# Expert weights in one ring of eight double places, with the expert loops unrolled by four

## The diff under test

The eight double places become one ring: transfer n of a stage goes into place n mod 8, where places 0 to 5 lie in the slot ring and 6 and 7 in the arena. Each transfer waits for the use of the one eight before it. Four experts have 24 transfers, three times round the ring, so the loops of all engines are unrolled by four instead of two, and each place has one semaphore. On the other engines the index arithmetic follows (u % 2 where two buffers alternate). The first weights of the dense stage after stage 1 wait for what the ring places hold last.

```diff
-            def moe1_chunk(group, d):
-                sp.dma_start(chunk_ap(moe1_at, d), moe1_source(group, d)).then_inc(part_full[1][d], 16)
-
-            def moe1_spare(group, d):
-                sp.dma_start(spare[d], moe1_source(group, d)).then_inc(spare_full[1][d], 16)
+            def moe1_chunk(group, u, d):
+                p = (u * CHUNKS + d) % PLACES
+                sp.dma_start(place_ap(moe1_at, p), moe1_source(group, d)).then_inc(place_full[1][p], 16)
...
+            def moe1_next(it, u, d):
+                before = u * CHUNKS + d - PLACES
+                used1(before % CHUNKS, it * UNROLL + before // CHUNKS + 1)
+                moe1_chunk(it * UNROLL + u, u, d)
...
-            with eng.Fori(0, E // GROUP[n] // 2) as it:
-                for u in range(2):
-                    g = it * 2 + u
+            with eng.Fori(0, E // GROUP[n] // UNROLL) as it:
+                for u in range(UNROLL):
+                    g = it * UNROLL + u
...
-            for d in range(SPARES):
-                moe2_spare(1, d)
-            for d in range(SPARES, CHUNKS):
-                free2(d, 1)
-                moe2_chunk(1, d)
-            with sp.Fori(1, E // 2) as it:
+            for u in range(1, UNROLL):
                 for d in range(CHUNKS):
-                    free2(d, it * 2 - 1 if d < SPARES else it * 2)
-                    moe2_chunk(it * 2, d)
-                for d in range(SPARES):
-                    free2(d, it * 2)
-                    moe2_spare(it * 2 + 1, d)
-                for d in range(SPARES, CHUNKS):
-                    free2(d, it * 2 + 1)
-                    moe2_chunk(it * 2 + 1, d)
+                    if u == 1 and d < SPARES:
+                        moe2_chunk(u, u, d)
+                    else:
+                        moe2_next(0, u, d)
+            with sp.Fori(1, E // UNROLL) as it:
+                for u in range(UNROLL):
+                    for d in range(CHUNKS):
+                        moe2_next(it, u, d)
```

More of the change, by code:

```diff
@@ L38 @@
 SPARES = 4 // CHUNK
+PLACES = CHUNKS + SPARES
+UNROLL = 4
 SCRATCH = 2048
@@ L424, in program @@
         freed = sem("ring_freed")
-        part_full = {n: [sem(f"moe{n}_chunk_full{d}") for d in range(CHUNKS)] for n in (1, 2)}
-        spare_full = {n: [sem(f"moe{n}_spare_chunk_full{d}") for d in range(SPARES)] for n in (1, 2)}
+        place_full = {n: [sem(f"moe{n}_place_full{p}") for p in range(PLACES)] for n in (1, 2)}
         def slot_ap(i, shape):
@@ L430, in slot_ap, with place_ap @@
             return v.rearrange("p (a b) -> p a b", b=shape[1])
-        def chunk_ap(at, d):
-            s = (at + d * CHUNK) % RING
+        def place_ap(at, p):
+            if p >= CHUNKS:
+                return spare[p - CHUNKS]
+            s = (at + p * CHUNK) % RING
             return ring[:, s:s + CHUNK, :].rearrange("p a b -> p (a b)")
@@ L522, in moe1_source, with used1 @@
                 return A["moe_w_" + name][bass.ds(group * (4 // CHUNK) + part, 1)].rearrange("e p c -> p (e c)")
-            def moe1_chunk(group, d):
-                sp.dma_start(chunk_ap(moe1_at, d), moe1_source(group, d)).then_inc(part_full[1][d], 16)
-            def moe1_spare(group, d):
-                sp.dma_start(spare[d], moe1_source(group, d)).then_inc(spare_full[1][d], 16)
+            def moe1_chunk(group, u, d):
+                p = (u * CHUNKS + d) % PLACES
+                sp.dma_start(place_ap(moe1_at, p), moe1_source(group, d)).then_inc(place_full[1][p], 16)
             s1, s2 = S[1, "first"], S[2, "first"]
-            def free1(d, groups):
+            def used1(d, groups):
                 sp.wait_ge((gates_used, s1["hidden"], s1["down"])[d * CHUNK // 4], groups)
+            def moe1_next(it, u, d):
+                before = u * CHUNKS + d - PLACES
+                used1(before % CHUNKS, it * UNROLL + before // CHUNKS + 1)
+                moe1_chunk(it * UNROLL + u, u, d)
             for d in range(CHUNKS):
                 sp.wait_ge(freed, moe1_at + (d + 1) * CHUNK - RING)
-                moe1_chunk(0, d)
+                moe1_chunk(0, 0, d)
             sp.wait_ge(filled, nth(filled, ("mod columns", 5)))
-            for d in range(SPARES):
-                moe1_spare(1, d)
-            for d in range(SPARES, CHUNKS):
-                free1(d, 1)
-                moe1_chunk(1, d)
-            with sp.Fori(1, E // 8) as it:
-                for d in range(CHUNKS):
-                    free1(d, it * 2 - 1 if d < SPARES else it * 2)
-                    moe1_chunk(it * 2, d)
-                for d in range(SPARES):
-                    sp.wait_ge(gates_used, it * 2)
-                    moe1_spare(it * 2 + 1, d)
-                for d in range(SPARES, CHUNKS):
-                    free1(d, it * 2 + 1)
-                    moe1_chunk(it * 2 + 1, d)
+            for u in range(1, UNROLL):
+                for d in range(CHUNKS):
+                    if u == 1 and d < SPARES:
+                        moe1_chunk(u, u, d)
+                    else:
+                        moe1_next(0, u, d)
+            with sp.Fori(1, E // GROUP[1] // UNROLL) as it:
+                for u in range(UNROLL):
+                    for d in range(CHUNKS):
+                        moe1_next(it, u, d)
             for i in range(n1, len(chunks)):
@@ L557, in _ @@
                 if at - RING < front2_at:
-                    d = (at - RING - moe1_at) % RING // CHUNK
-                    free1(d, E // 4 - 1 if d < SPARES else E // 4)
+                    last = E // GROUP[1] * CHUNKS - PLACES + (at - moe1_at) % RING // CHUNK
+                    used1(last % CHUNKS, last // CHUNKS + 1)
                 else:
@@ L568, in moe2_source, with moe2_chunk, used_by2 @@
                 return w.rearrange("e p c -> p (e c)")
[L570 to L576, removed]
+            def moe2_chunk(e, u, d):
+                p = (u * CHUNKS + d) % PLACES
+                sp.dma_start(place_ap(moe2_at, p), moe2_source(e, d)).then_inc(place_full[2][p], 16)
+            def used_by2(d, experts):
                 ups = 8 // CHUNK
@@ L584, in free2, with moe2_next @@
                     sp.wait_ge(used2, experts * (CHUNKS - 2) - (CHUNKS - 2) + (d + 1 if d < ups else d))
+            def moe2_next(it, u, d):
+                before = u * CHUNKS + d - PLACES
+                used_by2(before % CHUNKS, it * UNROLL + before // CHUNKS + 1)
+                moe2_chunk(it * UNROLL + u, u, d)
             for d in range(CHUNKS):
                 sp.wait_ge(freed, min(n1 + moe2_at + (d + 1) * CHUNK - RING - front2_at, len(chunks)))
-                moe2_chunk(0, d)
+                moe2_chunk(0, 0, d)
             sp.wait_ge(emptied, nth(emptied, ("O", 2, 15)))
-            for d in range(SPARES):
-                moe2_spare(1, d)
-            for d in range(SPARES, CHUNKS):
-                free2(d, 1)
-                moe2_chunk(1, d)
-            with sp.Fori(1, E // 2) as it:
-                for d in range(CHUNKS):
-                    free2(d, it * 2 - 1 if d < SPARES else it * 2)
-                    moe2_chunk(it * 2, d)
-                for d in range(SPARES):
-                    free2(d, it * 2)
-                    moe2_spare(it * 2 + 1, d)
-                for d in range(SPARES, CHUNKS):
-                    free2(d, it * 2 + 1)
-                    moe2_chunk(it * 2 + 1, d)
+            for u in range(1, UNROLL):
+                for d in range(CHUNKS):
+                    if u == 1 and d < SPARES:
+                        moe2_chunk(u, u, d)
+                    else:
+                        moe2_next(0, u, d)
+            with sp.Fori(1, E // UNROLL) as it:
+                for u in range(UNROLL):
+                    for d in range(CHUNKS):
+                        moe2_next(it, u, d)
             for tt in range(TT):
@@ L1185, in group_tile @@
             def group_tile(it, u, j, shape):
[L1187 to L1193, removed]
+                part, at = j % CHUNK, u * CHUNKS + j // CHUNK
+                p = at % PLACES
+                pe.wait_ge(place_full[1][p], it * (16 * UNROLL * CHUNKS // PLACES) + 16 * (at // PLACES) + 16)
+                w = place_ap(moe1_at, p)
                 return w[:, part * SLOT:(part + 1) * SLOT].rearrange("p (a b) -> p a b", b=shape[1])
@@ L1218, in rows2 @@
             def rows2(it, u, j):
[L1220 to L1228, removed]
+                part, at = j % CHUNK, u * CHUNKS + j // CHUNK
+                p = at % PLACES
+                if part == 0:
+                    pe.wait_ge(place_full[2][p], it * (16 * UNROLL * CHUNKS // PLACES) + 16 * (at // PLACES) + 16)
+                w = place_ap(moe2_at, p)
                 return [w[:, part * SLOT + n * D:part * SLOT + (n + 1) * D] for n in range(2)]
@@ L1233, in hidden2 @@
                     for r in range(2):
-                        mm(ps[64 * r:64 * r + 64, 1 + n, :], esel16[u][0:96], bias16[0:96, n * D + r * 512:n * D + (r + 1) * 512],
```

(27 more changed lines are left out.)

## The computation

```python
def expert_block(args):
    xe, e = args
    gu = xe @ w_gu[e] + b_gu[e]
    x_glu = jnp.minimum(gu[:, :D_FF], SWIGLU_LIMIT)
    x_lin = jnp.clip(gu[:, D_FF:], -SWIGLU_LIMIT, SWIGLU_LIMIT)
    act = (x_lin + 1) * (x_glu * jax.nn.sigmoid(SWIGLU_ALPHA * x_glu))
    return act @ w_dn[e] + b_dn[e]
```

## Baseline

| | |
|---|---|
| time, median of 3 runs | 1982.6 us (1978.81 to 1987.2) |
| the profiled execution: time, span | 1975.73 us, 1973.9 us |
| mean granted TensorE clock | 0.978 |
| busy: PE, DVE, ACT | 91%, 26%, 20% of the span |
| moved by DMA | 626.81 MB, mean 318 GB/s |
| w_gu transfers into the ring: 96, median to landing | 25.5 us |

### Profiler output for the unedited kernel

One profiled execution on the slowest core, in us unless ns is written; L12 is line 12 of the kernel. 1 busy time (PEld: TensorE's weight loads), 2 busy tenths in 40 slices (PEclk: granted clock), 3 DMA queues, 4 the chain that ended last, 5 costly groups with the idle time before them and its releaser, 6 DMA issues.

```text
span 1973.9 us, 27226 instructions
## 1 busy us (share of the span) xinstructions
PE 1793.9 (91%) x10815; PEld 988.7 (50%) x10816; DVE 522.7 (26%) x1208; ACT 394.9 (20%) x912; POOL 51.0 (3%) x109
## 2 busy tenths in 40 slices
PE   7999999986867999899999999998897999989987
PEld 4766777754544667678743333333333333333332
DVE  4685331132212240342541111111111111111112
ACT  3343552021101220433111110011110111101111
POOL 0040000000000010100010000000000000000000
PEclk9999999998978999999999999999999999999999
DMA  9979315439999752423466999999999799999996
GB/s 398 409 268 394 138 65 216 168 150 394 422 411 413 303 109 93 84 59 102 167 261 257 428 427 428 427 429 427 429 427 428 292 427 428 428 428 428 427 428 284
DMA packets 57691, 626.81 MB, mean 318 GB/s; under 512 B 7360, under 2 KB 11456, under 8 KB 13472
## 3 DMA queue, kind: packets, MB, share of 16 engines
q1 hardware_dynamic: 55744, 620.09, 76.2%
q0 software_dynamic: 1584, 4.33, 2.1%
q10 hardware_dynamic: 272, 1.05, 0.1%
HBM read 624.39 MB, written 1.05 MB: 317 GB/s over the span
## 4 chain that ended last, share of the span: by engine, by line
PE 59%; DMA 32%; DVE 3%; issue 3%; ACT 2%; DVEq 0%; SPq 0%; ACTq 0%
PE ps L500 57%; DMA ring<-in_w_gu_dram 27%; DMA ring<-in_moe_w_gate_dram 4%; PE ps L667 2%; DMA ring<-in_w_dn_dram 1%; ACT arena L1549 1%; ACT arena L1720 1%; DMA hN<-in_x_dram 1%; DVE stat L2114 0%; DVE arena L2131 0%; SPq L525 0%; PE ps L663 0%; DVEq L1992 0%; DVE hN L2007 0%; DVE rstd L1963 0%
## 5 line engine op out<-in xcount | busy, mean ns | idle before, releaser
L500 PE MATMUL ps<-ring,arena 128*64 128x512 f32 (+2 forms) x4416 | 734.9, 553 | 97.7 <-DMA ring<-in_w_gu_dram 48.5
L500 PEld LDWEIGHTS ps<-ring,arena 128*64 128x64 f32 (+1 forms) x4416 | 242.6, 128 | 534.6 <-issue 418.0
L500 PE MATMUL ps<-arena 128*32 128x256 f32 (+13 forms) x2434 | 382.6, 452 | 38.3 <-ACT arena L1549 15.5
L500 PEld LDWEIGHTS ps<-arena 128*64 128x64 f32 (+8 forms) x2434 | 171.2, 146 | 225.3 <-issue 157.7
L500 PE MATMUL ps<-hT,ring 128*128 128x256 f32 (+1 forms) x960 | 236.1, 401 | 5.0 <-DVE hT L2040 2.0
L500 PEld LDWEIGHTS ps<-hT,ring 128*128 128x128 f32 x960 | 179.4, 191 | 60.5 <-issue 35.6
L1549 ACT ACTIVATE arena<-ps 128x512 f32<-128x512 f32 (+4 forms) x191 | 104.7, 571 | 312.2 <-PE ps L500 178.2
L2385 DVE TENSOR_SCALAR arena<-ps 128x512 f32<-128x512 f32 (+1 forms) x34 | 23.0, 676 | 509.5 <-PE ps L500 509.5
L1815 ACT ACTIVATE arena<-ps,mod,gain 128x128 f32<-128x128 f32 x176 | 66.1, 458 | 422.4 <-PE ps L500 422.4
L1827 ACT ACTIVATE arena<-arena 128x512 f32<-128x512 f32 (+1 forms) x44 | 25.3, 575 | 567.4 <-DVE arena L2385 375.9
L500 PEld LDWEIGHTS ps<-arena,hN 128*128 128x128 f32 x896 | 104.6, 193 | 32.4 <-issue 18.0
(11 more groups left out here) (306 smaller groups left out, 908.3 us busy)
## 6 DMA issues: line engine op xcount, KB each, us to landing
ring<-in_w_gu_dram SPq DMA_DIRECT2D x96, 2048.0 KB, 25.5
ring<-in_w_dn_dram SPq DMA_DIRECT2D x64, 2048.0 KB, 21.4
arena<-in_w_gu_dram SPq DMA_DIRECT2D x32, 2048.0 KB, 27.3
ring<-dense_dram SPq DMA_DIRECT2D x56, 1024.0 KB, 8.9
ring<-in_moe_w_up_dram SPq DMA_DIRECT2D x16, 2048.0 KB, 15.7
ring<-in_moe_w_down_dram SPq DMA_DIRECT2D x16, 2048.0 KB, 15.0
ring<-in_ada_w_dram SPq DMA_DIRECT2D x24, 1024.0 KB, 18.0
ring<-in_w_mod_dram SPq DMA_DIRECT2D x24, 1024.0 KB, 7.8
```

What stands on the lines that cost most here:

```text
L500: ins = nc.tensor.matmul(*a, start=start, stop=stop, **k)
```

## On the chip

The kernel now needs 5.9% more time.

| | before | after |
|---|---|---|
| time, median (4 runs each) | 1980.7 us (1976.61 to 1987.2) | 2098.82 us (2089.73 to 2107.89) |
| ratio, 95% interval | | 1.0593 (1.0537 to 1.065) |
| the profiled execution: span | 1973.9 us | 2106.1 us |
| mean granted TensorE clock | 0.978 | 0.942 |
| moved by DMA, mean rate | 626.81 MB, 318 GB/s | 628.34 MB, 298 GB/s |

The account below looks back on a forecast made before the run. The prediction took weight transfers (29.4 us an expert) and TensorE (about 26.6 us) to bound the kernel by turns, with gains only where transfers stop. 1982.6 less 18 and 4 gave 1960.6, say 1961 us, range 1953 to 1974.

Parts of the forecast that it names:

- The instructions executed stay the same; fewer returns of the loop are worth under 2 us.: Unrolled loops: executed instructions do not change, and returning less often saves under 2 us.
- The way to a slower end: Loop returns: if 11.73 us idle is instruction supply, four more such waits give 2008 us; slower by over 0.5%: 0.05.
- Transfers stop where an expert has a second block, and start 7.4 us sooner; with the small gap 9 us, twice, 18 us.: Second expert stage: held transfers wait for the running expert's first place, not its third; gain 18 us over two stops.
- the small gap: Second expert stage, behind each stop: fifth transfer waits for the down weights; closing this saves some 1.5 to 1.9 us.
- First stage 4 us.: First expert stage: up weights issued after 64 matmuls instead of 128, 3.6 us sooner; with other short gaps 4 us.
- The sum.: Whole kernel: 1982.6 - 18 - 4 = 1960.6, say 1961 us.

## Looking back

### Why the prediction was wrong

**The main cause of the outcome.** TensorE's loop body in the second expert stage no longer fitted into what the engine holds of its program. Unrolled by two it is about 1,416 matmuls and weight loads, by four about 2,832, most of it code for further blocks, which only two of 32 experts run. From then on the blocks of the program had to be fetched again in every turn (101 instruction packets in that stage against 5), and the jump over the code for a further block took 6206 ns in median where it had taken 208. TensorE stood idle between most experts for 3.2 to 10.6 us, 138.6 us in 30 waits, and 50 to 60 us more went because after such waits it ran at a lower granted clock (0.92 over the stage, 0.99 before). Shown by four kernels: with the unrolling alone and the places as before, 2104.2 us; with the ring and the unrolling but the further blocks' code left only where it is needed, 1947.8 us; with the kernel before and never-run matmuls added to its body, 1987.1 us at about 1,656 instructions and 2314.4 us at about 1,816 (the kernel before itself: 1980 to 1983 us).

The Trainium skill, "Runtime: NRT & Kernel Launch", section "Instruction fetch mechanics", says that TensorE has instruction memory for 2048 instructions, refilled in blocks of 16 KiB (256 instructions) through a DMA queue, and that a taken branch to a target outside "the current 2-page window" has to wait for a fetch. The traces agree on the blocks (19 packets were 0.31 MB in the changed kernel) and on the waits at the jumps. They differ on the window: in the kernel before, the return of the second stage's loop goes back over more than 1,400 instructions and took 208 ns in median, without an instruction packet from 1300 to 1500 us. On the size too the runs decide for this loop, where about 1,816 matmuls and weight loads, and some tens of other instructions, were already too many.

**"The instructions executed stay the same; fewer returns of the loop are worth under 2 us."** This is the step that failed: it put the longer loop bodies at nothing, and they cost 151 us: the change as made took 2098.8 us, the same ring and unrolling with a short body 1947.8. The sentence is true of TensorE's work (10815 and 10801 matmuls in the profiles, of which a few can be missing), but the time depended on the instructions that lie in the loop, run or not.

**The way to a slower end.** The prediction named it: a wait of 11.73 us at a return of the first stage's loop with no releaser, which might be instruction supply. It then gave it four more such waits, 2008 us, and slower by over 0.5% a chance of 0.05. Both were mis-sized. The reason given, that the second stage of before showed only 0.5 us at a return, was evidence for a body that fits (1,416) and none for one twice as long. The trace of before had the comparison: the first stage, whose body is about 1,764 instructions by the same count, shows 34 instruction packets from 420 to 660 us, and the second stage not one from 1300 to 1500 us:

```profile
q1 hardware_dynamic: 6323, 87.98, 88.1%
q8 instruction: 34, 0.56, 0.9%
```

A body of 2,832 lies far on the wrong side. And the waits came at the jumps within a turn too, 30 of them and not four: seven at returns of the second stage's loop, 9.55 to 10.57 us each and 69.6 us in all, and as much again at and behind the other jumps. In the first stage, where the wait of 11.73 us had been read, the "issue" waits fell from 55.9 to 46.0 us. The lowered clock was in no part of the forecast.

**Transfers stop where an expert has a second block, and start 7.4 us sooner; with the small gap 9 us, twice, 18 us.** Right, where the body is kept short: with the ring and the shortened code the part behind the first such block took 906.0 us instead of 924.4, 18.4 us less. In the changed kernel itself none of it reached the end, as TensorE's program and no longer the transfers set the pace (48.5 us of waiting for w_gu transfers before, none in the list after).

**First stage 4 us.** The right direction: in that same kernel it was 7.8 us shorter, partly because its instruction waits fell too (55.9 to 20.8 us); how much is the ring's was not measured.

**The sum.** 1961 us was forecast; the ring with a short body measured 1947.8, the change as made 2098.8.

Two sizes that look odd come from how many slow jumps stand in a row. A wait is about 3.5 us behind one and about 10 us at the return of the loop, where two follow each other. And the body of about 1,816 costs more (319.6 us idle) than that of 2,832 (138.6 us), as its added condition makes two slow jumps in each expert (over the further block and over the never-run matmuls, 4177 and 5940 ns in median), and 143 instruction packets arrived in the stage against 101. With the weight traffic cut to an eighth from the fifth expert on, the waits from 1200 to 1960 us were 46.8 us instead of 98.8, so sharing the DMA engines is about half of it.

What stays open: why the jump into the second of four turns takes only 1.5 to 2.4 us and leaves no wait at the jump but one of 1.0 to 2.1 us within the expert; how long one block takes to come; and where between 1,656 and 1,816 the limit lies. The two runs beside it were executed once each, but differ by 327 us, and the kernel before spread over 11 us.

### What to carry to other kernels

Before unrolling a loop, count all of its body on the busiest engine, branches that hardly ever run included, and look whether instruction packets or jumps of several us appear within the loop in the trace: if they do, or if the count comes near that of a loop where they do, the unrolling has a price that no count of executed instructions shows. Code for rare cases that is copied into every turn is what to shrink first; here that alone turned 5.9% slower than before into 1.6% faster than before, though as run it holds only for inputs whose large experts fall on the right turns. An idle stretch put down to "issue" right behind a jump is a lead to be followed, not a rest term.
